# Hybrid decoder block on eight cores: 1/rms broadcast through memory, squares summed between key passes, one retention block in a single plain pass

### What is the reference?

```python
h = concatenate([meta (16 tokens), x (1024 tokens)])          # width 1024
u = rmsnorm(h, norm_mix_g)
qa, ka, va, qr, kr, vr, gr_out, g_a, g_r = split(u @ w_in)
y_da = diff_attention(qa, ka, va)      # 8 heads, two causal ALiBi maps each, softmax, a = p0 - lam * p1
o_ret = retention(qr, kr, vr)          # 4 heads, causal, decay gamma_h ** distance, no softmax
y_ret = head_rms(o_ret) * silu(gr_out)
h = h + (sig(g_a) * (y_da @ w_proj_da) + sig(g_r) * (y_ret @ w_proj_ret)) @ w_out
h = h + relu(rmsnorm(h, norm_mlp_g) @ w_up) ** 2 @ w_down
out = rmsnorm(h, final_norm_g)[:, 16:]                        # all in float32
```

### Which lines change?

1/rms of the tokens is turned into 9 rows of 128 by one transpose (step `rsT`), copied by ScalarE, stored to a buffer in memory, and loaded back with a broadcast to all 128 partitions; the diagonals and the six broadcast matmuls are gone. The matmuls that sum the squares over partitions lie between the key passes of row tile 6 of head 1 (`stats`), and VectorE computes 1/rms directly behind them. The steps around are reordered, and gate passes are moved. In the retention's sum, key block 6 covers query blocks 6 and 7 alone (128 columns; before: blocks 4 to 7, 256 columns) and is one plain pass in place of three; the rest of the tokens' split is written for blocks 0 to 5 and block 6 apart.

```diff
...
 LAST_BLOCK = BLOCKS - 1
+RET_PLAIN = LAST_BLOCK - 1
 KEYS = list(range(BLOCKS)) + [BLOCKS]
 DA_FIRST = [0, 1, 2, 2, 4, 5, 6, 7, 0]
-RET_FIRST = [0, 1, 2, 3, 4, 4, 4, 7, 0]
+RET_FIRST = [0, 1, 2, 3, 4, 4, 6, 7, 0]
+
+
+SCORE_FIRST = [min(f, 4) for f in RET_FIRST]
 DA_COLS, RET_COLS = DA_HEADS * OWN, RET_HEADS * OWN
...
     "S g S k k k T g g",
-    "S k S g g k k g T g",
+    "S k S k g k g g T g",
     "S k S k g g k g T g",
-    "S k S k k g T g g",
-    "S g S g g g g T",
+    "S k S k k g T g g g",
+    "S g S g g g T",
 )
...
     plan += [("qr", k) for k in range(KT)] + [("stats",), ("K", 1, 3)]
-    plan += [("qa", k) for k in range(KT)] + [("bcast",)] + gate[:2] + [("qrT",)] + gate[2:4]
-    plan += [("t", h, dk) for h in range(RET_HEADS) for dk in range(2)] + gate[4:6]
+    plan += [("qa", k) for k in range(2)] + [("rsT",)] + [("qa", k) for k in range(2, KT)] + gate[:1] + [("qrT",)] + gate[1:2]
+    plan += [("t", h, dk) for h in range(RET_HEADS) for dk in range(2)] + gate[2:6]
     plan += [("score", n) for n in range(9)] + [gate[6]]
...
 behind_step = lambda s, n: PLAN[STEP[s] + n]
-COMBINE_AT = {behind_step(("S", h, 1), n): h for h, n in enumerate((2, 2, 2, 2, 3, 2, 2, 3))}
+COMBINE_AT = {behind_step(("S", h, 1), n): h for h, n in enumerate((2, 2, 2, 2, 2, 2, 2, 3))}
 ROUND_AT = {behind_step(("K", h, 3), 2): h for h in range(2, DA_HEADS)}
...
 WEIGHT_KINDS = ("qr", "t", "qa", "gate", "retV", "daV", "wr", "wd", "wo", "up", "down")
+KEYS_NORMED = ("qa", 5)
 TAILS = {kind: [(kind, k) for k in range(n - ENDS[kind][0], n)] for kind, n in (("wd", KT), ("wo", KT), ("down", FF // P))}
...
         return (9800, 4900, 4200, 3500, 2850, 2850, 2850, 2850, 5500)[s[1]]
-    return {"K": 2860, "stats": 2400, "bcast": 1400, "S": 970, "T": 1000, "retU": 3800, "daU": 7000,
+    return {"K": 2860, "stats": 3850, "rsT": 120, "S": 970, "T": 1000, "retU": 3800, "daU": 7000,
             "daV": 1780, "t": 1780, "qrT": 900, "qaT": 900, "yrT": 600, "ydT": 600,
...
         return 0, 1250
-    return {"bcast": (0, 1350), "qrT": (0, 1100), "qaT": (0, 2300), "S": (1550, 1350),
+    return {"rsT": (0, 700), "qrT": (0, 1100), "qaT": (0, 2300), "S": (1550, 1350),
             "retU": (0, 700), "yrT": (0, 600), "daU": (0, 700), "ydT": (0, 700), "mT": (0, 600), "uT": (0, 1250),
...
         return 0, 1550
-    if s == ("qa", 1):
-        return 0, 5900
-    return {"bcast": (1300, 2500), "score": (0, 700),
+    if s == KEYS_NORMED:
+        return 0, 2500
+    return {"stats": (0, 3500), "score": (0, 700),
             "qaT": (1100, 5100), "T": (0, 1050), "retU": (700, 700), "yrT": (600, 650), "daU": (0, 700),
...
 P_FIRST = ("K", 4, 0)
-P_SPLIT_AT = {("K", 4, 1): [(0, 2)], ("K", 4, 3): [(2, 4)], ("K", 5, 1): [(4, LAST_BLOCK), (BLOCKS, 9)]}
+P_SPLIT_AT = {("K", 4, 1): [(0, 2)], ("K", 4, 3): [(2, 4)], ("K", 5, 1): [(4, RET_PLAIN), (BLOCKS, 9)]}
 A_SPLIT_AT = {("retU", d + 1): js for d, js in enumerate(((0,), (1,), (2,), (3,), (4, 5), (6,), (8,)))}
...
             x_raw.append(at(f"x_raw{k}", o + PITCH, [D]))
-            x_lo.append(at(f"x_lo{k}", o + PITCH, [LAST_BLOCK * P], F32R))
+            x_lo.append((at(f"x_lo{k}", o + PITCH, [RET_PLAIN * P], F32R),
+                         at(f"x_rest{k}", o + LAST_BLOCK * P, [P], F32R)))
 
...
         raw_in = [ctx.enter_context(nc.semaphore(f"raw_in{n}")) for n in range(len(last_of))]
+        rs_dram = nc.dram_tensor("rs_rows", (9, P), F32).ap()
         block = ctx.enter_context(nc.Block())
...
 
-        key_sums, meta_row = psum[:, 0, 384:402], psum[:, 0, 416:416 + META]
+        key_sums, key_rows = psum[:, 0, 384:402], psum[0:9, 1, 384:384 + P]
         QRT_BANKS = (0, 1)
...
 
-        score_met = lambda cols, j: ret_met(cols, min(j, LAST_BLOCK - 1) if j < BLOCKS else j)
+        score_met = lambda cols, j: cols.rearrange("p (h q) -> p h q", q=P)[:, :, SCORE_FIRST[j] * OWN:]
 
...
             eng.wait_ge(S["w_hi"], hi_count[tile])
+            if tile[0] == "x":
+                rest = slice(RET_PLAIN * P, LAST_BLOCK * P)
+                engine.tensor_tensor(lo[1][:, :], raw[:, rest], hi[:, rest].bitcast(F32), ALU.subtract)
+                lo = lo[0]
+                hi = hi[:, 0:RET_PLAIN * P]
             if key_scale(tile) != 1.0:
...
 
-                freed = (("gate_out", 2 * g + 1 - 2) if g else ("rbc", 1),) if k == 0 else ()
+                freed = (("gate_out", 2 * g + 1 - 2) if g else ("qa_out", 1),) if k == 0 else ()
                 return rows(OWN_BANKS, xo_hi[:, k, :], xo_lo[:, k, :], ("gate", g, k), k == 0, k == KT - 1, freed)
...
 
+            def keys_of_tile(h, k, n):
+
+                w_h, w_l = weights(("K", h))
+                pe.wait_ge(S["xt_lo"], k + 1)
+                cols, part = slice(k * P, (k + 1) * P), slice(n * PART, (n + 1) * PART)
+                return passes(psum[:, KEY_BANKS[h == 1][n], 0:PART], w_h[:, cols], w_l[:, cols],
+                              xt_hi[k][:, part], xt_lo[k][:, part], k == 0, k == KT - 1)
+
             def keys(h, q):
...
                     pe.wait_ge(S["p_out"], 9)
-                w_h, w_l = weights(("K", h))
-                for k in (2 * q, 2 * q + 1):
-                    pe.wait_ge(S["xt_lo"], k + 1)
-                    cols = slice(k * P, (k + 1) * P)
+                for k in (2 * q, 2 * q + 1) if (h, q) != (1, 3) else (KT - 1,):
                     for n in range(3):
-                        part = slice(n * PART, (n + 1) * PART)
-                        mm = passes(psum[:, KEY_BANKS[h == 1][n], 0:PART], w_h[:, cols], w_l[:, cols],
-                                    xt_hi[k][:, part], xt_lo[k][:, part], k == 0, k == KT - 1)
+                        mm = keys_of_tile(h, k, n)
                 return mm
...
 
-                pe.wait_ge(S["ones"], 2)
+                pe.wait_ge(S["ones"], 1)
                 pe.wait_ge(S["sq_sum"], KT - 1)
-                for j in KEYS:
-                    mm = nc.tensor.matmul(key_sums[:, 2 * j:2 * j + 2], xt_raw[:, 0, key_cols(j)], ones[:, 0:2],
-                                          start=True, stop=True)
+                for n in range(3):
+                    keys_of_tile(1, KT - 2, n)
+                    for j in KEYS[3 * n:3 * n + 3]:
+                        mm = nc.tensor.matmul(key_sums[:, 2 * j:2 * j + 2], xt_raw[:, 0, key_cols(j)], ones[:, 0:2],
+                                              start=True, stop=True)
                 return mm
 
-            def broadcast():
-
-                for part, ready in enumerate(("rstd", "rstd_lo")):
-                    pe.wait_ge(S[ready], 1)
-                for n, bank in enumerate(OWN_BANKS):
-                    pe.wait_ge(S["qa_out"], n + 1)
-                    for part in range(2):
-                        nc.tensor.matmul(psum[:, bank, :], ones_r[:, :], diag[part][:, n * BANK:(n + 1) * BANK],
-                                         start=part == 0, stop=part == 1)
-                for part in range(2):
-                    mm = nc.tensor.matmul(meta_row, ones_r[0:META, :], diag[part][0:META, BLOCKS * P:],
-                                          start=part == 0, stop=part == 1)
-                return mm
+            def turn_norms():
+                pe.wait_ge(S["const_in"], 16 * 3)
+                pe.wait_ge(S["rstd"], 1)
+                return nc.tensor.transpose(key_rows, rstd[:, 0:9], ident[:, :])
 
...
                 rows = slice(j * P, (j + 1) * P)
-                return x_hi[d][:, rows], x_lo[d][:, rows]
-
-            def last_block_pass(out, d, probs):
-
-                nc.tensor.matmul(out, x_raw[d][:, LAST_BLOCK * P:], probs, start=False, stop=False)
+                return x_hi[d][:, rows], x_lo[d][0][:, rows] if j < RET_PLAIN else x_lo[d][1][:, :]
+
+            def raw_pass(out, d, j, probs):
+
+                nc.tensor.matmul(out, x_raw[d][:, j * P:(j + 1) * P], probs, start=False, stop=False)
 
...
                         mm = meta_pass(out, d, ret_probs(p_hi, j, slice(0, P)))
-                    elif j == LAST_BLOCK:
-                        last_block_pass(out, d, ret_probs(p_raw, j))
+                    elif j >= RET_PLAIN:
+                        raw_pass(out, d, j, ret_probs(p_raw, j))
                     else:
...
                         elif j == LAST_BLOCK:
-                            last_block_pass(out, d, a)
+                            raw_pass(out, d, j, a)
                         else:
...
                     return stats()
-                if kind == "bcast":
-                    return broadcast()
+                if kind == "rsT":
+                    return turn_norms()
                 if kind == "qr":
...
 
-            pe.wait_ge(S["ones"], 2)
+            pe.wait_ge(S["ones"], 1)
             warm_up(6)
...
                     ended("S", h - 2, 1)
-                else:
-                    ended("bcast")
                 for c in range(2):
...
 
-            def norm_row():
-                for n, b in enumerate(OWN_BANKS):
```

(68 more changed lines are left out.)

### What did one profiled run look like?

The page is one execution under the profiler, slowest core; times in us unless marked ns, Lnnn a source line. Parts: engine busy times, 40 slices in busy tenths (PEclk is TensorE's granted clock), DMA queues, the critical chain, the costliest instruction groups (busy, mean ns, idle before and its releaser), DMA issues.

```text
span 557.0 us, 7252 instructions; the slowest of 8 cores (549.8 to 557.0 us)
## 1 busy us (share of the span) xinstructions
PE 535.1 (96%) x2810; PEld 472.6 (85%) x2810; DVE 380.0 (68%) x505; ACT 314.1 (56%) x406; POOL 0.2 (0%) x4
## 2 busy tenths in 40 slices
PE   6999899999999999999899999999999899999995
PEld 5998689899999998998688877888897678888884
DVE  3996824184555878797789657425327779998985
ACT  5867413061444566575886574544227667868772
POOL 0000000000000000000000000000000000000000
PEclk9888878888888999999899999999999999999998
DMA  8999922301521044247785573584239999999980
GB/s 238 330 344 320 336 76 72 153 1 38 189 76 38 2 152 139 92 185 235 257 237 180 188 214 126 156 283 166 76 85 329 321 345 334 312 340 346 315 294 38
DMA packets 30562, 110.84 MB, mean 199 GB/s; under 512 B 3520, under 2 KB 3904, under 8 KB 30400
## 3 DMA queue, kind: packets, MB, share of 16 engines
q1 hardware_dynamic: 30384, 110.18, 60.2%
q10 hardware_dynamic: 144, 0.20, 0.1%
HBM read 109.84 MB, written 0.52 MB: 198 GB/s over the span
## 4 chain that ended last, share of the span: by engine, by line
PE 84%; DVE 6%; DMA 5%; ACT 2%; issue 2%; SPq 0%; ACTq 0%; DVEq 0%
PE psum L704 24%; PE psum L706 24%; PE psum L705 24%; DMA w_raw<-in_w 4%; PE psum L793 3%; PE psum L735 2%; PE psum L929 2%; PE psum L827 1%; PE psum L828 1%; DMA xt_raw<-in_xt 1%; PE psum L834 1%; PE psum L852 1%; DVE z L1425 1%; DVE ks L1340 1%; PE psum L848 0%
## 5 line engine op out<-in xcount | busy, mean ns | idle before, releaser
L1074 ACT ACTIVATE w_hi<-w_raw 128x1024 fp32r<-128x1024 f32 x168 | 173.8, 1057 | 86.0 <-DMA w_raw<-in_w 52.2
L692 DVE TENSOR_TENSOR w_lo<-w_raw,w_hi 128x1024 fp32r<-128x1024 f32 x161 | 189.3, 1218 | 43.7 <-ACT w_hi L1074 43.2
L704 PE MATMUL psum<-xt_hi,w_hi 128*128 128x348 f32 x192 | 65.0, 339 | 1.6 <-DVE xt_lo L1350 1.3
L705 PE MATMUL psum<-xt_lo,w_hi 128*128 128x348 f32 x192 | 64.5, 336 | 0.0
L706 PE MATMUL psum<-xt_hi,w_lo 128*128 128x348 f32 x192 | 64.5, 336 | 0.0
L704 PE MATMUL psum<-w_hi,xo_hi 128*128 128x512 f32 x96 | 41.7, 435 | 1.8 <-DVE w_lo L692 1.0
L706 PE MATMUL psum<-w_hi,xo_lo 128*128 128x512 f32 x96 | 41.1, 428 | 0.0
L704 PEld LDWEIGHTS psum<-xt_hi,w_hi 128*128 128x128 f32 x192 | 39.0, 203 | 2.3 <-issue 2.2
L705 PE MATMUL psum<-w_lo,xo_hi 128*128 128x512 f32 x96 | 40.9, 426 | 0.0
L705 PEld LDWEIGHTS psum<-xt_lo,w_hi 128*128 128x128 f32 x192 | 39.1, 204 | 0.0
L706 PEld LDWEIGHTS psum<-xt_hi,w_lo 128*128 128x128 f32 x192 | 39.1, 203 | 0.0
(11 more groups left out here) (209 smaller groups left out, 1099.3 us busy)
## 6 DMA issues: line engine op xcount, KB each, us to landing
w_raw<-in_w SPq DMA_DIRECT2D x184, 512.0 KB, 14.3
xt_raw<-in_xt SPq DMA_DIRECT2D x8, 522.0 KB, 11.8
x_raw<-in_w SPq DMA_DIRECT2D x8, 512.0 KB, 6.7
decay<-in_decay SPq DMA_DIRECT2D x1, 1504.0 KB, 6.9
bias<-in_dist SPq DMA_DIRECT2D x1, 522.0 KB, 3.2
xo_raw<-in_xo SPq DMA_DIRECT2D x1, 512.0 KB, 16.1
xq<-in_x_own SPq DMA_DIRECT2D x1, 512.0 KB, 17.5
xm_raw<-in_meta SPq DMA_DIRECT2D x1, 512.0 KB, 4.9
```

The lines of the kernel that those rows point to most:

```text
L692: return engine.tensor_tensor(lo[:, :], raw[:, 0:lo.shape[-1]], hi[:, :].bitcast(F32), ALU.subtract)
L704: nc.tensor.matmul(out, st_hi, mv_hi, start=first, stop=False)
L705: nc.tensor.matmul(out, st_hi, mv_lo, start=False, stop=False)
L1074: return nc.scalar.activation(dst, src, func, scale=scale)
```

### How long did it take before?

| | |
|---|---|
| median of 3 runs | 556.96 us (555.24 to 557.03) |
| profiled execution | 558.81 us, span of its slowest core 557.0 us |
| spans of the 8 cores | 549.8 to 557.0 us, mean granted TensorE clock 0.932 to 0.940 |
| TensorE busy | 535.1 us (96%) |
| VectorE, ScalarE busy | 380.0 us (68%), 314.1 us (56%) |
| DMA | 110.84 MB, mean 199 GB/s |
| chain that ended last | PE 84%, DVE 6%, DMA 5%, ACT 2%, issue 2% |

### Did it help?

The kernel now needs 1.5% more time.

The changed kernel takes 563.62 us (median of 4 runs, 563.59 to 563.87). The kernel before, on the same chip, took 556.1 us (median of 4 runs, 554.73 to 557.03). The ratio is 1.0153, with a 95% interval of 1.0132 to 1.0174: slower by 1.5%, about 7.5 us. I had forecast 553.7 us.

A forecast was written before the change was run, and what follows sets the result against it. TensorE was taken to set the time around the change, busy in almost the whole of the first 200 us. Terms -2.4 - 1.0 - 1.0 + 0.8 + 0.3 = -3.3 us gave 553.7 us, within 551.0 to 557.2.

The forecast's parts named there:

- the broadcast's gap: TensorE's 3.5 us between last query pass and first gate pass; less 0.9 query-copy wait and 0.15 transpose, saving 2.4 us.
- slow passes behind it: Seven passes after the old broadcast, 0.43 us apart instead of 0.26; perhaps 1.0 of 1.2 us saved.
- block 6: Retention's sum: three 256-column passes, 0.36 us, become one of 128 columns, about 0.25 or 0.22; eight times 0.12 saves 1.0 us.
- the way through memory: 0.5 MB more through full DMA engines, ScalarE waiting for the store and VectorE for the load, delaying weights' parts: costs 0.8 us.
- the moved gate rows: Gate rows taken from the last two heads leave less work to hide the softmax: costs 0.3 us.
- The strongest way to the other side: Broadcasting load lands after 70 us, not about 65; keys' scaling holds VectorE and TensorE 5 us or more; slower, chance 0.10.

### Why was the prediction wrong?

The prediction said: the broadcast's gap goes (-2.4 us, and -1.0 us of slow passes behind it), block 6 gives -1.0 us, the way through memory costs 0.8 us, the moved gate rows 0.3 us; 553.7 us in all. Measured were 563.6 us against 556.1 us before, a ratio of 1.0153 (1.0132 to 1.0174).

**The main cause is the way through memory, a term that was sized at 0.8 us and measures 11 us.** On one chip the changed kernel (with a second store and load added later, in a quiet stretch, for which neither TensorE nor VectorE waited) took 551.5 us. The changed kernel without any store and load, VectorE writing ones instead, took 540.0 us there, and the kernel before 542.1 us. So without the way through memory the change is faster than before (0.9966 there, 0.9955 on another chip), and with it slower (1.0173).

**The step that failed is the latency of two dependent transfers beside a full weight stream.** The prediction put the landing at about 65 us, without a row for how long the store or the load takes. In the profile of the changed kernel the store was issued at 59.0 us and took 5.5 us, the load was issued at 64.5 us and took 10.4 us (its small partner, for the 16 meta tokens, 11.4 us), and VectorE could scale the keys only at 76.45 us. The prediction had read that the DMA engines were full up to 70 us, and that ScalarE and VectorE would wait for the transfers. It put 0.8 us on the added bytes and these waits together, and in its sum nothing on a wait of TensorE. The bytes are 0.5 MB in some 110 MB. What costs is the time of each transfer beside the stream: the store's first packet came 4 us behind its issue, the load had no packet in its first 3 us, and then held 47% of the engines while the weights held 51%. Repeated in the scores, where the stream rests, the same load landed in 3.0 to 4.0 us and the same store within 1.4 us. The Trainium skill, "DMA: Bandwidth & Descriptors", section "Queues, rings and completion order", says that each DMA engine goes round between the queues that have work, packet by packet. By that rule, the trace agrees once the load moves (47% to 51%), while the 3 us before its first packet are seen only in the trace, and their cause stays open.

**Too little work hid the wait, and the clock made it dearer.** TensorE had one gate row between the queries' last pass and the transposes that need the scaled keys, so 13.7 us of standing VectorE became 7.7 us of idle TensorE in the first profile, and 8.9 us on a core near full clock on another chip. Behind the idle the granted clock was 0.50, the 1.2 GHz level, and the passes ran 0.43 us apart, where they come 0.23 us apart at 2.4 GHz; that and a late weight tile add over 2 us. The Trainium skill, "TensorE: Matmul & The Clock Gate", section "HAM oscillation — how this bites in real kernels", warns of such idle stretches; the trace agrees with the fall to 1.2 GHz behind the idle. The kernel before with an idle of 10.4 us put in the same place took 551.9 us in one execution, against 540.3 us without it, so as far as one execution shows an idle here is paid in full. With four more gate rows moved into the wait, the idle for the keys fell to 1.3 us and the ratio to 1.0049 (1.0033 to 1.0065).

**The strongest way to the other side had the right mechanism.** It said: the load crawls beside the weights, lands after 70 us, TensorE is held for 5 us or more with the clock falling again, 559.5 us. It landed at about 76 us, held TensorE for 7.7 us, and the time was 563.6 us. It was given a chance of 0.10 for no reason that a row supports: the profile before had rows to size it by (KB, median us from issue to landing):

```profile
w_raw<-in_w SPq DMA_DIRECT2D x184, 512.0 KB, 14.3
bias<-in_dist SPq DMA_DIRECT2D x1, 522.0 KB, 3.2
```

The second is a table loaded at 125.9 us, where the engines were mostly free. The 14.3 us of the weight tiles hold the wait behind earlier tiles of their own queue too, so they bound the load's time rather than give it.

**The gains were there, and smaller.** Without the way through memory the change gains 1.8 us on one chip (0.9966 of 542) and 2.4 us on another (0.9955 of 540), where the forecast's other terms come to 4.1 us. The term for slow passes behind the old gap, 1.0 us, had nothing to give on the second of these: with the old broadcast in place, the passes behind its gap ran 0.23 us apart there. Block 6 saves 0.13 us in each of eight sums by the starts of its passes, as forecast; alone, it gave a ratio of 0.9988 (0.9962 to 1.0015), in which 1 us can't be told from none. The 0.3 us for the moved gate rows was not measured alone, and what is left of the difference is not accounted for.

**The late clock is not needed for the loss, but its cause is open.** In the first comparison the changed kernel was granted 0.98 in 100 to 200 us (0.84 before) and 0.90 in the feed-forward (0.98 before), whose span grew from 98.5 to 104.6 us. In the later series the cores of the runs compared had 0.98 to 1.00 with both kernels, and the ratio of the changed kernel (with its extra pair) was the same within the intervals, 1.0173 against 1.0153. So where the clock did not shift, the loss was as large. Nor does the change have to shift it: in the profile of the changed kernel with the extra pair, four cores had TensorE idle for 7.2 to 8.0 us and were still granted 0.81 from about 20 to 175 us and 0.98 in the last 105 us, as in the kernel before. The Trainium skill, "TensorE: Matmul & The Clock Gate", section "Seeing it yourself", describes a peak-current limit that takes a whole die to 13/16 of the clock when three or more of its cores run dense matmuls, for as long as the load lasts. The stretch at 0.81 agrees in size. In length and reach the measurements differ, and they decide: from 190 to 260 us TensorE was busy for 69.6 of 70 us on the slowest core of the kernel before and was granted 1.00, and in the later profile two of the four cores of a die were at 0.81 and two at 1.00. What made the pattern differ in the first profile of the changed kernel stays open.

### What carries over to other kernels?

A value sent through memory costs two whole transfer latencies in a row, and their size must be read where they will run: beside a saturated weight stream, issue to landing was 5.5 us for 4.5 KB and 10.4 us for 512 KB, against at most 1.4 us and 3.0 to 4.0 us in a quiet stretch. Before replacing a few matmuls by such a trip, count the independent work that TensorE has between the issue of the store and the first use; here it needed some 17 us and had about 10. A gap of 3.5 us in TensorE can be removed at a profit only by something that doesn't open a longer one. Here the new one was 7.7 us and more, and over 2 us of slow passes came behind it.

### What was unexpected of the hardware?

- A transfer on ScalarE's queue had no packet moved in the first 3 to 4 us after its issue while SyncE's queue kept all 16 engines busy; a 4.5 KB store took 5.3 to 6.2 us there, over the cores of two profiles, and at most 1.4 us in a quiet stretch.
- The kernel before took 556.1 us in the first comparison and 540.3 and 542.1 us in two later series. In the first, all cores were granted 0.81 from about 20 to 185 us; in the later ones the cores of the runs compared had 0.98 to 1.00 on average. The ratio of the change was nevertheless the same within its intervals.
- In one later profile of the changed kernel, cores 0, 1, 4 and 5 were granted 0.81 from about 20 to 175 us while cores 2 and 3 of the same die as 0 and 1, and 6 and 7 of the same die as 4 and 5, had 1.00.
